# Turning the gathered x rows of a mixture of experts on VectorE in 32x32 blocks

### What does this kernel compute?

```python
def hier_moe(u, w_rg, b_rg, w_re, b_re, w_gate, w_up, w_down):
    ...
    x_rows = uf[row_tok].reshape(n_blocks, MOE_BLOCK, D_)

    def run_block(args):
        xb, e = args
        hid = jax.nn.silu(xb @ w_gate[e]) * (xb @ w_up[e])
        return hid @ w_down[e]
```

### Which lines change?

VectorE transposes the gathered rows from SBUF straight to `x_t`, in 32x32 blocks: for each of three groups of 32 tokens (a slab) four instructions, one for each group of 32 partitions that the features go to. TensorE's transposes of x, the PSUM banks they used and the two copies of `x_t` are gone. In a body VectorE turns the rows of expert e + 2 between the two halves of hid. The gather into a buffer waits for the third slab of the expert before in that buffer. At the entry, TensorE's first product waits for two slabs of expert 0.

```diff
 # end of the stage before: scalar, vector, tensor
-                act.wait_ge(sem("x_turned"), 1)
-                act.activation(x_t[0][:, 0:KD // 2, :], ps[:, 4, 0:KD // 2 * CAP]..., ACT.Copy).then_inc(sem("x_first_ready"), 1)
...
-                dve.wait_ge(sem("x_turned"), 1)
-                dve.tensor_copy(x_t[0][:, KD // 2:, :], ps[:, 5, 0:KD // 2 * CAP]...).then_inc(sem("x_last_ready"), 1)
-                dve.wait_ge(sem("x_last_ready"), 1)
+                dve.wait_ge(sem("x_rows_loaded0"), 16)
+                for j in range(3):
+                    turn_slab(dve, x_rows[0], x_t[0], j).then_inc(sem("x_turned"), 1)
+                dve.wait_ge(sem("x_turned"), 3)
...
-                pe.wait_ge(sem("x_rows_loaded0"), 16)
-                for k_ in range(KD):
-                    mm = pe.transpose(ps[:, 4 + k_ // 4, ...], x_rows[0][0:CAP, k_ * P:(k_ + 1) * P], ident[0:CAP, 0:CAP])
-                mm.then_inc(sem("x_turned"), 1)
-                keep_busy(pe, ps, cst, 7, 1)
                 for b in range(2):
                     pe.wait_ge(sem(f"first_weights_loaded{b}"), 16 * 2)
-                pe.wait_ge(sem("x_first_ready"), 1)
-                pe.wait_ge(sem("x_last_ready"), 1)
+                pe.wait_ge(sem("x_turned"), 2)
...
+def turn_slab(dve, rows, turned, j):
+
+    for g in range(4):
+        ins = dve.transpose(turned[g * 32:(g + 1) * 32, :, j * 32:(j + 1) * 32],
+                            rows[j * 32:(j + 1) * 32, :].rearrange("t (k q f) -> t k q f", q=4, f=32)[:, :, g, :])
+    return ins
 # the experts: gpsimd
-                    pool.wait_ge(sem("x_turned"), e - 2)
+                    pool.wait_ge(sem("x_turned"), 3 * (e - 2))
 # scalar: x_first(e + 2, ...), a copy of half of the turned x from PSUM, is gone
 # vector
+                def turn_x(e, b):
+                    for j in range(3):
+                        turn_slab(dve, x_rows[b], x_t[b], j).then_inc(sem("x_turned"), 1)
...
                 def body(e):
                     b = e % BUFS
                     hidden1(e)
+                    if e == 0:
+                        dve.wait_ge(sem("x_rows_loaded1"), 16)
+                        turn_x(1, 1)
+                    elif e + 2 < NE:
+                        dve.wait_ge(sem(f"x_rows_loaded{(e + 2) % BUFS}"), 16 * ((e + 2) // BUFS + 1))
+                        dve.wait_ge(sem("up2_done"), e)
+                        turn_x(e + 2, (e + 2) % BUFS)
                     hidden2(e)
...
                     if e == 0:
-                        x_last(1, 1)
-                    if e + 2 < NE:
-                        x_last(e + 2, (b + 2) % BUFS)
+                        dve.wait_ge(sem("x_rows_loaded2"), 16)
+                        turn_x(2, 2)
 # tensor
                 def x_ready(e):
-                    pe.wait_ge(sem("x_first_ready"), e + 1)
-                    pe.wait_ge(sem("x_last_ready"), e + 1)
+                    pe.wait_ge(sem("x_turned"), 3 * e + 3)
...
-                    if is_at(e, 0):
-                        turn_x(1, 1, 0)
-                    if has_two_after(e):
-                        turn_x(e + 2, *two_after(b, n))
                     turn_hid(e)
```

More of the change, by code:

```diff
@@ L177 @@
         "w_down_loaded0", "w_down_loaded1", "w_down_loaded2",
-        "tm_rv_stored", "inv_stored", "meta_stored0", "meta_stored1", "meta_stored2", "x_turned", "x_first_ready", "x_last_ready", "gate1_done")
+        "tm_rv_stored", "inv_stored", "meta_stored0", "meta_stored1", "meta_stored2", "x_turned", "gate1_done")
 MATRIX = 4 * KD * DE
@@ L1882, in _ @@
                 act.wait_ge(sem("u2_stored"), 16 * NTX)
-                act.wait_ge(sem("x_turned"), 1)
-                act.activation(x_t[0][:, 0:KD // 2, :], ps[:, 4, 0:KD // 2 * CAP].rearrange("p (k t) -> p k t", t=CAP), ACT.Copy
-                               ).then_inc(sem("x_first_ready"), 1)
-                act.wait_ge(sem("x_first_ready"), 1)
             @block.vector
@@ L2246, in _ @@
                 dve.wait_ge(sem("slot_row_ready"), 2)
-                dve.wait_ge(sem("x_turned"), 1)
-                dve.tensor_copy(x_t[0][:, KD // 2:, :], ps[:, 5, 0:KD // 2 * CAP].rearrange("p (k t) -> p k t", t=CAP)).then_inc(sem("x_last_ready"), 1)
-                dve.wait_ge(sem("x_last_ready"), 1)
+                dve.wait_ge(sem("x_rows_loaded0"), 16)
+                for j in range(3):
+                    turn_slab(dve, x_rows[0], x_t[0], j).then_inc(sem("x_turned"), 1)
+                dve.wait_ge(sem("x_turned"), 3)
             @block.tensor
@@ L2728, in _ @@
                 keep_busy(pe, ps, cst, 4, 5)
-                pe.wait_ge(sem("x_rows_loaded0"), 16)
-                for k_ in range(KD):
-                    mm = pe.transpose(ps[:, 4 + k_ // 4, (k_ % 4) * CAP:(k_ % 4 + 1) * CAP], x_rows[0][0:CAP, k_ * P:(k_ + 1) * P], ident[0:CAP, 0:CAP])
-                mm.then_inc(sem("x_turned"), 1)
-                keep_busy(pe, ps, cst, 7, 1)
                 for b in range(2):
                     pe.wait_ge(sem(f"first_weights_loaded{b}"), 16 * 2)
-                pe.wait_ge(sem("x_first_ready"), 1)
-                pe.wait_ge(sem("x_last_ready"), 1)
+                pe.wait_ge(sem("x_turned"), 2)
                 for k_ in range(KD):
@@ L2825, in one_before @@
             return (b - 1) % BUFS, (n - 1 if b == 0 else n)
-        def two_after(b, n):
-            return (b + 2) % BUFS, (n + 1 if b > 0 else n)
         def over_extra(eng, body, begin=None, end=None):
@@ L2843, in is_at @@
             return isinstance(e, int) and e == value
-        def has_two_after(e):
-            return not isinstance(e, int) or e + 2 < NE
         LAST_B, LAST_N = (NE - 1) % BUFS, (NE - 1) // BUFS
@@ L2927, in more @@
                 def more(n):
-                    pool.wait_ge(sem("x_turned"), NE)
+                    pool.wait_ge(sem("x_turned"), 3 * NE)
                     pool.wait_ge(sem("more_row_ready"), n)
@@ L2959, in _ @@
             def _(act):
[L2960 to L2963, removed]
                 def tanh1(e):
@@ L3001, in body @@
                     tanh2(e)
-                    if is_at(e, 0):
-                        x_first(1, 1)
-                    if has_two_after(e):
-                        x_first(e + 2, (b + 2) % BUFS)
                     hid_turned(e)
@@ L3028, in more @@
                     e = n + (NE - 1)
-                    x_first(e, 0)
                     tanh1(e)
@@ L3237, in more @@
                     dve.tensor_copy(more_row[:], slot_row[:, bass.ds(n + (NE - 1), 1)]).then_inc(sem("more_row_ready"), 1)
-                    x_last(e, 0)
+                    dve.wait_ge(sem("more_x_loaded"), n * 16)
+                    dve.wait_ge(sem("up2_done"), e)
+                    turn_x(e, 0)
                     hidden1(e)
@@ L3271, in _ @@
             def _(pe):
[L3272 to L3278, removed]
                 def in_halves(bank, b, w):
@@ L3345, in body @@
                     pb, pn = one_before(b, n)
+                    x_ready(e)
                     if not is_at(e, 0):
-                        x_ready(e)
                         pe.wait_ge(sem(f"w_gate_loaded{b}"), 16 * (n + 1))
@@ L3369, in more @@
                     e = n + (NE - 1)
-                    turn_x(e, 0, None)
                     x_ready(e)
```

### What does the profiler show before the change?

One profiled execution on the slowest core, in us unless ns is written; L12 is line 12 of the kernel. 1 busy time (PEld: TensorE's weight loads), 2 busy tenths in 40 slices (PEclk: granted clock), 3 DMA queues, 4 the chain that ended last, 5 costly groups with the idle time before them and its releaser, 6 DMA issues. The chain is left out here.

```text
span 1307.5 us, 34089 instructions
## 1 busy us (share of the span) xinstructions
PE 1254.8 (96%) x15190; PEld 987.8 (76%) x15190; DVE 643.3 (49%) x1211; ACT 364.1 (28%) x789; POOL 117.2 (9%) x111
## 2 busy tenths in 40 slices
PE   7999999999999989999999899999999999999994
PEld 6999999999999777888876566666666666666651
DVE  6456566589898347777766122222222222222236
ACT  6435325212343153333331011111111111111114
POOL 2011011000000013111112100000000000000022
PEclk9999999999999999999998999999999999999997
DMA  6136666774544496776527999999999999999997
GB/s 245 49 123 160 171 198 154 219 199 137 157 134 133 125 335 208 227 213 208 179 92 248 347 405 415 416 411 419 420 417 419 417 418 415 408 403 427 430 416 295
DMA packets 153835, 366.42 MB, mean 280 GB/s; under 512 B 53472, under 2 KB 109024, under 8 KB 141552
## 3 DMA queue, kind: packets, MB, share of 16 engines
q1 hardware_dynamic: 143808, 329.75, 69.5%
q0 software_dynamic: 5888, 20.97, 4.3%
q10 hardware_dynamic: 4032, 14.16, 2.9%
HBM read 295.48 MB, written 69.37 MB: 279 GB/s over the span
## 5 line engine op out<-in xcount | busy, mean ns | idle before, releaser
L1249 PE MATMUL ps<-u_hi,w_hi 128*128 128x344 f32 (+1 forms) x712 | 234.1, 329 | 0.1
L1249 PE MATMUL ps<-u_lo,w_hi 128*128 128x344 f32 (+1 forms) x712 | 230.0, 323 | 0.0
L1249 PE MATMUL ps<-u_hi,w_lo 128*128 128x344 f32 (+1 forms) x712 | 229.1, 322 | 0.0
L1249 PEld LDWEIGHTS ps<-u_hi,w_hi 128*128 128x128 f32 x712 | 135.1, 190 | 5.2 <-issue 3.3
L1249 PEld LDWEIGHTS ps<-u_lo,w_hi 128*128 128x128 f32 x712 | 135.0, 190 | 0.0
L1249 PEld LDWEIGHTS ps<-u_hi,w_lo 128*128 128x128 f32 x712 | 134.9, 189 | 0.0
L2980 ACT ACTIVATE y_out<-ps 64x512 f32<-64x512 f32 x64 | 38.0, 593 | 208.2 <-PE ps L3324 207.8
L3068 DVE SCALAR_TENSOR_TENSOR hid<-act,ps 128x128 f32<-128x128 f32 x32 | 9.2, 288 | 164.3 <-ACT act L2971 164.3
L3077 DVE COPY y_out<-ps 32x256 f32<-32x256 f32 x126 | 53.1, 421 | 49.0 <-PE ps L3334 47.7
L2917 POOL DMA_INDIRECT x_rows<-u_rows,slot_row x29 | 26.5, 913 | 426.6 <-PE ps L3277 426.0
L3063 DVE SCALAR_TENSOR_TENSOR hid<-hid,ps 128x256 f32<-128x256 f32 x32 | 13.5, 421 | 83.4 <-PE ps L3284 83.4
(11 more groups left out here) (455 smaller groups left out, 2420.1 us busy)
## 6 DMA issues: line engine op xcount, KB each, us to landing
first_down_raw<-in_moe_w_down SPq DMA_DIRECT2D x11, 2048.0 KB, 40.1
second_up_raw<-in_moe_w_up SPq DMA_DIRECT2D x11, 2048.0 KB, 36.7
second_down_raw<-in_moe_w_down SPq DMA_DIRECT2D x11, 2048.0 KB, 39.7
third_gate_raw<-in_moe_w_gate SPq DMA_DIRECT2D x10, 2048.0 KB, 33.4
third_up_raw<-in_moe_w_up SPq DMA_DIRECT2D x10, 2048.0 KB, 36.5
third_down_raw<-in_moe_w_down SPq DMA_DIRECT2D x10, 2048.0 KB, 40.3
gate_raw<-in_moe_w_gate SPq DMA_DIRECT2D x10, 2048.0 KB, 33.8
up_raw<-in_moe_w_up SPq DMA_DIRECT2D x10, 2048.0 KB, 36.9
```

The lines of the kernel that those rows point to most:

```text
L1249: mm = pe.matmul(z_of(n, r_), w[n % 3][:, k_, :], a[:, k_, c0:c1], start=(k_ == 0 and i == 0), stop=(k_ == KD - 1 and i == 2))
```

### How long did it take before?

| what | value |
|---|---|
| median of 3 runs (lowest to highest) | 1319.65 us (1312.92 to 1321.99) |
| the profiled execution's own time | 1309.36 us |
| its span | 1307.5 us |
| TensorE (PE) busy | 1254.8 us, 96% |
| VectorE (DVE) busy | 643.3 us, 49% |
| ScalarE (ACT) busy | 364.1 us, 28% |
| DMA over the span | 366.42 MB, mean 280 GB/s |

### What happened to the run time?

Run time went up by 1.5%.

The changed kernel takes 1337.47 us (median of 4 runs, 1330.04 to 1339.45), the kernel before 1316.74 us (1312.92 to 1321.99): ratio 1.015, 95% interval 1.0105 to 1.0196. It is slower, by about 21 us between the medians. The profiled execution took 1339.45 us, with a span of 1337.6 us.

A forecast was written before the change was run, and what follows sets the result against it. TensorE and the DMA engines were both taken as full, with the DMA rate setting the period after the change: 29 x 0.1 + 2 = about 5 us gained, less about 1 us at the entry; likeliest 1316 us, range 1302 to 1324.

The forecast's parts named there:

- TensorE and the DMA engines are both full: Expert stage: TensorE has no gap, 16.98 us per expert; DMA share 1.00 and 1.01 at 416 to 424 GB/s.
- the 0.81 us taken from TensorE would turn into waits for weights: Expert stage: removing eight x transposes would give 23 us over 29 bodies if TensorE alone set the pace; instead it waits.
- the time from a w_down load's issue to its use shrinks from 42.17 to 39.7 us: w_down loads: the window spans three turnings, loses 3 x 0.81 = 2.4 us, and falls below the 40.1 us landing.
- the DMA rate, 416 to 421 GB/s, sets the period: Expert stage: bytes unchanged, 416 GB/s sustained and 421 at best, so the period shrinks by about 0.1 us.
- a gain of 0.1 us a body and a reserve of 2 us would give 5 us: Expert stage: 29 x 0.1 plus w_down's spare 2 us, cashed once, gives about 5 us.
- twelve transposes take 5.1 us and fit the gap of 5.1 us before the second half of hid: VectorE: twelve 32x256 transposes at a copy's 421 ns take 5.1 us, just fitting its idle 5.1 us per expert.
- the entry costs about 1 us: Entry: VectorE turns the first x rows before the first product, taking about 1 us off the gain.
- The rival named as strongest: VectorE: transposes of 1.1 us, twelve taking 13.2 us, make hid's second half 5 us late, 1464 us; slower by over 1%: 0.09.

### Why was the prediction wrong?

The forecast was 1316 us, between 1302 and 1324 us; the changed kernel took 1337.47 us, 1.5% more than the kernel before. The main cause of the slowdown is the time of a DMA issue that nobody meant to move. GpSimd fetches the next rows into a buffer as soon as its old rows are turned. TensorE turned them at the end of a body (one round of the expert loop), 0.86 us ahead of the store of y, and the two small transfers travelled together. VectorE turns them in the middle, so the gather goes out about 6 us ahead of the store. Beside weight loads alone the gather lowers the DMA engines' total from about 428 to 337 GB/s; beside weights and store together the total is 393 GB/s. Of this the weights get 261 GB/s with gather and store together and 267 with the gather alone, against 341 with the store alone and 427 with neither: beside the gather the store costs the weights nearly nothing, and apart from it they pay for both. Moving only the gather's issue back next to the store took the changed kernel from 1337.47 to 1320.49 us (ratio to the kernel before 1.003, interval 0.9994 to 1.0066). Moving only the gather's issue away from the store in the kernel before gave the whole loss (1334.14 us, 1.0152). The sizes agree. Before, gather and store take 0.35 x 17.0 = 5.95 us of a body at 393 GB/s, which against 427 is a loss of 5.95 x (1 - 393 / 427) = 0.47 us; after, the gather takes 0.33 x 17.8 = 5.9 us at 337, a loss of 1.24 us, and the store alone, at 426, next to none. The difference is 0.77 us of the 0.82 us by which a body grew. These shares and rates are means over the expert stage, from one profiled execution of each kernel.

Point by point:

- That TensorE and the DMA engines are both full, and that the 0.81 us taken from TensorE would turn into waits for weights: right. In the changed kernel the chain of waits runs through the landings of w_down. With the gather's issue back beside the store, putting eight transposes that nothing uses on TensorE, as much work as it had lost, changed nothing that can be measured (1.0052 of the time before, beside 1.003).
- That the time from a w_down load's issue to its use shrinks from 42.17 to 39.7 us, under the 40.1 us of a landing: right as a mechanism. The landing itself went to 43.6 us, which the step did not foresee.
- That the bytes are unchanged and the DMA rate, 416 to 421 GB/s, sets the period: this step failed. The bytes were unchanged (366.4 MB), but the rate in the expert stage fell to about 397. The step took the rate as a property of the DMA engines, when it was a property of this order of transfers, and so the sum had no term for the gather's new place, which cost 0.8 us a body. The row for it was within reach: the gather waited for TensorE's line of the x transposes in the kernel before, and the diff changes that very wait, `x_turned`.
- That a gain of 0.1 us a body and a reserve of 2 us would give 5 us: the gain didn't come. Even with the gather back beside the store a body takes 17.26 us, not 16.9. The term was also too small by its own numbers: from 416 to 421 GB/s a body of 16.98 us shrinks by 0.20 us, which over 29 bodies would have made the gain 7.8 us. The 421 was an estimate; the rows it came from read 416 and 424.
- That twelve transposes take 5.1 us and fit the gap of 5.1 us before the second half of hid: 12 x 435 ns = 5.2 us, and 5.4 us from first to last. That is right to within 0.1 us, by which they push the second half of hid back when they are added to the kernel before; there they cost nothing that can be measured (1.0004, interval 0.9973 to 1.0036). The Trainium skill, VectorE: DVE Perf Modes, section The three transpose paths, says that VectorE's transpose works on blocks of 32x32 only and goes to SBUF. The kernel is written in such blocks, and the trace shows its result going to `x_t` in SBUF, twelve instructions of 32x256 an expert; the 311 ns that the section gives for 128x128 in bf16 is another case than the 435 ns of 32x256 in float32 here.
- That the entry costs about 1 us: the first product starts 3.75 us after the first rows can be turned (729.87 - 726.12), where it was 2.76 us (725.33 - 722.57), so 1.0 us there. More followed. In the first body VectorE's transposes come ahead of hid, so TensorE idles 3.0 us, and over 745 to 750 us its granted clock is 0.63, a mean of time at 1.2 and time at 2.4 GHz; one product of gate takes 6.33 us instead of 3.67.
- The rival named as strongest, transposes of 1.1 us that would give 1464 us, was not what happened: one takes 435 ns. Its own sum didn't hold either, as 13.2 us of transposes in a gap of 5.1 us would have come 8.1 us late, not 5. The rival that did happen was missing.

The timeline of the changed kernel where the first body ends (start us, us), and its row of busy time and clock (us, busy time of PE, PEld, DVE, ACT, POOL, granted clock, DMA share, GB/s):

```profile
746.67 5.40 DVE L2741 STREAM_TRANSPOSE x_t<-x_rows 32x256 f32<-32x256 f32 x12
...
746.90 0.66 PE L3295 MATMUL ps<-consts,hid 128*128 128x128 f32 x2 [3.01 <-DVE hid L3053]
...
747.71 6.33 PE L3266 MATMUL ps<-second_gate_raw,x_t 128*64 128x256 f32 x32
```

```profile
745.00:750.00 5.00, 3.10 (x15) 1.83 (x17) 4.71 (x13) 0.49 (x1) 0.91 (x1) 0.63 1.00 382
```

The ledger between the two profiled executions, 1337.6 - 1307.5 = 30.1 us: 3.35 us arise ahead of the first gather (720.74 against 717.39), in a stage that the change doesn't touch and whose end lay between 714.39 and 720.74 us in the five kernels that were profiled beside the kernel before; 4.85 us from there to the load at 813.25 us (entry and first bodies); 19.7 us in the next 24 bodies; 2.2 us after them. Some of the 30 us is therefore spread between executions, and the medians differ by 20.7 us.

What stays open: the last 0.3 to 0.5%, with the gather back beside the store. The entry is one candidate, the body of 17.26 to 17.39 us against 17.01 another. In the packets the rate with neither gather nor store under way is 419 GB/s with the gather back in place against 427 in the kernel before, but it is also 420 in the kernel before with only its gather moved, so VectorE's transposes are not what tells them apart. The lower mean isn't spread evenly. Most 16 KB packets of such stretches take 611 ns, but in runs of some 10 us all of them take about 680 to 700 ns, and the total falls with them. Here with the gather back beside the store, then in the kernel before:

```profile
1013.00:1017.00 4.00, 4.00 (x120) 3.12 (x112) 0.87 (x3) 0.35 (x2) 0.00 (x0) 1.00 1.00 377
```

```profile
1142.00:1152.00 10.00, 10.00 (x201) 7.27 (x199) 2.82 (x7) 2.34 (x5) 0.91 (x1) 1.00 1.03 395
```

Packets over 660 ns are 17 to 18% of those outside gather and store in the two runs with the gather back in place, 1% in the changed kernel, 4% in the kernel before, 9% there with only the gather moved, and under 1% there with only VectorE's transposes added, in one profiled execution each. What starts such a run of slow packets, and whether the change makes them more frequent, is not shown. No run undid the entry alone. Why a gather beside weight reads lowers the total so much is not shown either: the traces give the rates, not the place in the memory or the engines where the time goes.

### What carries over to other kernels?

When an operation moves within a loop body, follow every semaphore it sets to the DMA issues that wait for it, and ask which transfers will then travel together. Where the DMA engines are full, as here, the order of transfers is part of the bandwidth: the time per byte read from one order didn't hold for the other. Work taken from TensorE, which was tied with the DMA engines as a limit, bought nothing here, so such a change is to be priced by its side effects.

### What did the runs show of the hardware?

- Small transfers mix unevenly. The gather of 96 rows of 4 KB beside reads of 16 KB per partition lowers the total to 337 GB/s, the store of 96 rows of 4 KB beside the same reads leaves it at 426 GB/s, and both together give 393 GB/s. While the gather was alone the 16 KB packets took 793 ns on average, against 611 ns at the median of all packets in the kernel before. The weight reads alone went at 267 GB/s beside the gather, 341 beside the store, 261 beside both and 427 beside neither.
- The Trainium skill, DMA: Bandwidth & Descriptors, section Where 436 GB/s comes from, puts the ceiling of the fabric at 435 GB/s. The traces agree for stretches with weights alone, 427 GB/s on average over the expert stage; a short window can read above it (441 GB/s over 10 us), as a packet is booked whole at its start. What the gather takes away lies below it.
- The DMA share read 1.00 to 1.01 in both kernels, at 416 and at 391 GB/s. A full share doesn't say that the engines move as much as they can.
- VectorE's transposes between groups of partitions, 435 ns each for 32x256 in float32, ran beside full DMA traffic without lowering its rate: 414 GB/s with them added, 416 without, over the same stretch.
